# Key and value weights loaded as f32 on the queue of the rows and cast on two engines, with an earlier eviction order at the head of a decoder layer

### What is the reference?

```python
def decoder_layer(x, ...):
    xn = rms_norm(x, g_mix)              # 2048 columns
    z = xn @ w_in                        # q 1024, k 256, v 256 columns, conv and gates
...
    k = k.reshape(b, t, N_KV_HEADS, HEAD_DIM)
    v = v.reshape(b, t, N_KV_HEADS, HEAD_DIM)
...
    merged = jax.nn.sigmoid(gate_c) * y_conv + jax.nn.sigmoid(gate_a) * y_attn
    h = x + merged @ w_o
    hn = rms_norm(h, g_ffn)
    return h + (jax.nn.silu(hn @ w_gate) * (hn @ w_up)) @ w_down, ...
```

### Which lines change?

Both weights now come as f32 on SyncE's queue, the values' between tiles 1 and 2 and the keys' between tiles 3 and 4, with no waits between them. They land in slots 2 to 5 of the weights' ring; ScalarE casts one half of each into its slot and GpSimd the other. ScalarE copies turned tile i ahead of the square of tile i+2, instead of behind it; the squares' discarded output goes into the bf16 buffer of the same tile. `HEAD` puts the first two key products after tiles 3 and 4 (before: after tiles 5 and 6), the values of tile 1 after tile 2, and those of tile 4 and 5 after tiles 5 and 6 as before. The queries' weights wait for the casts in place of the bias tables.

```diff
--- before.py
+++ after.py
@@ -154,7 +154,6 @@
         NX = 6
         xt = [at(KB(x), [D], F32) for x in (40, 48, 112, 120, 128, 136)]
         xn_b = [at(KB(58) + i * 4096, [D], BF16) for i in range(3)]
-        xjunk = at(KB(70), [D], BF16)
         tt_b = at(KB(56), [383], BF16)
         tr_b = at(KB(56) + 768, [383], BF16)
         rel_h = at(KB(56) + 1536, [16], BF16)
@@ -165,8 +164,9 @@
         g_row = at(KB(136), [D], F32)
         ones = at(KB(144), [128], F32)
         lt_h = at(KB(74), [8, 128], BF16)
-
-        lt_l = at(W0 + 5 * 8192, [8, 128], BF16)
+        lt_l = at(KB(70), [8, 128], BF16)
+
+        raw = [at(W0 + (2 + 2 * i) * 8192, [4096], F32) for i in range(2)]
 
         L2 = KB(120)
         ubuf = at(L2, [TP + 2], F32)
@@ -228,7 +228,8 @@
         K0, V0, Q0, CV0, GC0, GA0 = 0, 256, 512, 1536, 4608, 6656
         W_V, W_K, W_Q, W_CONV, W_MRG, W_O = 0, 1, 2, 6, 22, 46
         p_v, p_q, p_cb, p_mg, p_wo, p_gu, p_dn = (sem("p_" + n) for n in ("v", "q", "cb", "mg", "wo", "gu", "dn"))
-        loads = [(1, p_v, 10)] * 2
+
+        loads = [(0, p_v, 10)] * 2
         loads += [(1, p_q, (n + 1) * 6) for n in range(4)]
         loads += [(1, p_cb, (n // 2 + 1) * 3) for n in range(16)]
         loads += [(1 + n % 3 // 2, p_mg, (n // 3 + 1) * 24) for n in range(24)]
@@ -263,6 +264,7 @@
         n_sq, n_rs, n_xb, n_tp, n_ev0, n_ev1 = (sem("n_" + n) for n in ("sq", "rs", "xb", "tp", "ev0", "ev1"))
         b_mm, b_cp, g_lt = sem("b_mm"), sem("b_cp"), sem("g_lt")
         g_one, p_g, a_g = sem("g_one"), sem("p_g"), sem("a_g")
+        ld_raw, g_cast, a_cast = [sem("ld_rawv"), sem("ld_rawk")], sem("g_cast"), sem("a_cast")
         p_st, v_st, p_k, a_k, v_k, v_v, a_kvo, a_q, v_z, g_z = (sem(n) for n in ("p_st", "v_st", "p_k", "a_k", "v_k", "v_v", "a_kvo", "a_q", "v_z", "g_z"))
         p_cc, p_ch, a_cc, a_t1, v_hal, v_u, v_s1, v_s2, v_a, v_uo = (sem("cv_" + n) for n in ("cc", "ch", "ac", "t1", "hal", "u", "s1", "s2", "a", "uo"))
         v_cst = sem("v_cst")
@@ -323,8 +325,8 @@
 
 
         HEAD = {-1: [("b", r) for r in range(4)], 0: [("b", 4), ("b", 5)], 1: [("b", 6), ("b", 7)],
-                2: [("b", 8), ("v", 0)], 3: [("v", 1), ("v", 2)], 4: [("v", 3)], 5: [("k", 0), ("v", 4)],
-                6: [("k", 1), ("v", 5)], 7: [("v", 6)], 8: [("k", 2), ("v", 7)],
+                2: [("b", 8), ("v", 0), ("v", 1)], 3: [("v", 2), ("k", 0)], 4: [("k", 1), ("v", 3)], 5: [("v", 4)],
+                6: [("v", 5)], 7: [("v", 6)], 8: [("k", 2), ("v", 7)],
                 9: [("k", 3), ("k", 4), ("k", 5), ("v", 8), ("v", 9)]}
         head_bank, head_read = {}, []
         for i in range(-1, 10):
@@ -375,21 +377,25 @@
                     e.wait_ge(n_xb, i - NX + 1)
                 e.dma_start(out=xt[i % NX], in_=x_ext[i * 128:(i + 1) * 128, :]).then_inc(x_in[i % NX], 16)
 
+            def raw_load(i, c0):
+                e.dma_start(out=raw[i].rearrange("p (k n) -> p k n", k=KC),
+                            in_=w_in[:, c0:c0 + 256].rearrange("(k p) n -> p k n", p=128)).then_inc(ld_raw[i], 16)
+
             e.dma_start(out=g_row[0:1], in_=g_mix).then_inc(c_g, 16)
             e.dma_start(out=rel[0:33], in_=rel_ext).then_inc(c_rel, 16)
             e.dma_start(out=tt[0:33], in_=ttab).then_inc(c_tt, 16)
             e.dma_start(out=tr[0:33], in_=trev).then_inc(c_tr, 16)
+            e.dma_start(out=ident_f, in_=ident_d).then_inc(c_id, 16)
             x_load(0)
-            e.dma_start(out=ident_f, in_=ident_d).then_inc(c_id, 16)
+            x_load(1)
+            raw_load(0, V0)
             e.dma_start(out=sink_bc, in_=bcast_rows(sinks, 128)).then_inc(c_sk, 16)
             e.dma_start(out=hsel, in_=hsel_d).then_inc(c_hs, 16)
             e.dma_start(out=hmask, in_=hmask_d).then_inc(c_hm, 16)
-            x_load(1)
-
-            e.wait_ge(w_in_sem[W_V], 16)
-            for i in range(2, 5):
-                x_load(i)
-            e.wait_ge(w_in_sem[W_K], 16)
+            x_load(2)
+            x_load(3)
+            raw_load(1, K0)
+            x_load(4)
 
             e.wait_ge(p_g, 1)
             for i in range(5, 10):
@@ -468,18 +474,20 @@
                                 in_=cv[q].rearrange("p (i u d) -> p i u d", i=2, u=2)[:, :, u, :]).then_inc(ld_v[q % NVB], 16)
 
             e.memset(ones[0:1], 1.0).then_inc(g_one, 1)
-            load(W_V, w_in, 0, KC, V0, 256)
             e.memset(lt_h[0:33].bitcast(F32), 0.0).then_inc(g_lt, 1)
             e.memset(lt_l[0:33].bitcast(F32), 0.0).then_inc(g_lt, 1)
 
             e.wait_ge(v_setup, 23)
             e.memset(vz.rearrange("p t i u c -> p (t i u c)").bitcast(F32), 0.0).then_inc(g_z, 1)
             e.memset(kz.rearrange("p i u t -> p (i u t)").bitcast(F32), 0.0).then_inc(g_z, 1)
-            e.wait_ge(x_in[3], 16)
-            load(W_K, w_in, 0, KC, K0, 256)
+            for i in range(2):
+                e.wait_ge(ld_raw[i], 16)
+
+                e.tensor_copy(out=wslots[i][:, 2048:4096], in_=raw[i][:, 2048:4096]).then_inc(g_cast, 1)
 
             e.wait_ge(x_in[9 % NX], 16 * 2)
-            e.wait_ge(b_mm, 9)
+            e.wait_ge(g_cast, 2)
+            e.wait_ge(a_cast, 2)
             for qp in range(4):
                 load(W_Q + qp, w_in, 0, KC, Q0 + qp * 256, 256)
 
@@ -595,14 +603,16 @@
                         bias_sample(bk)
                 elif kind == "k":
                     if n == 0:
-                        wait_load(W_K)
+                        e.wait_ge(g_cast, 2)
+                        e.wait_ge(a_cast, 2)
                     e0, ne = E3[n // 2]
                     e.wait_ge(n_ev0, (e0 + ne) // 128)
                     e.wait_ge(n_ev1, (e0 + ne) // 128)
                     group(bk[:, 0:ne], [(wk(W_K, KC)[:, k, n % 2 * 128:(n % 2 + 1) * 128], xnT[:, k, e0:e0 + ne]) for k in range(KC)]).then_inc(p_k, 1)
                 else:
                     if n == 0:
-                        wait_load(W_V)
+                        e.wait_ge(g_cast, 1)
+                        e.wait_ge(a_cast, 1)
                     e.wait_ge(n_ev0, n + 1)
                     e.wait_ge(n_ev1, n + 1)
                     if n >= 8:
@@ -940,7 +950,9 @@
         def _(e):
             def square(i):
                 e.wait_ge(x_in[i % NX], 16 * (i // NX + 1))
-                e.activation(out=xjunk, in_=xt[i % NX], func=AF.Square, accum_out=stat[:, i:i + 1]).then_inc(n_sq, 1)
+                if i >= 3:
+                    e.wait_ge(n_tp, i - 2)
+                e.activation(out=xn_b[i % 3], in_=xt[i % NX], func=AF.Square, accum_out=stat[:, i:i + 1]).then_inc(n_sq, 1)
                 e.wait_ge(n_sq, i + 1)
                 e.activation(out=stat[:, i:i + 1], in_=stat[:, i:i + 1], func=AF.Sqrt, scale=1.0 / D, bias=EPS).then_inc(n_rs, 1)
 
@@ -968,14 +980,23 @@
             e.activation(out=rel_j[0:33], in_=rel[0:33], func=AF.Square)
             e.wait_ge(p_g, 1)
             e.activation(out=g_bc, in_=psum[:, 0:4, :].rearrange("p b n -> p (b n)"), func=AF.Identity).then_inc(a_g, 1)
+            def cast(w):
+
+                e.wait_ge(ld_raw[w], 16)
+                e.activation(out=wslots[w][:, 0:2048], in_=raw[w][:, 0:2048], func=AF.Identity).then_inc(a_cast, 1)
+
             square(0)
-            for i in range(11):
+            for i in range(10):
+                if i in (1, 3):
+                    cast(i // 2)
                 if i + 1 < 10:
                     square(i + 1)
+                evict(i)
                 if i >= 1:
-                    evict(i - 1)
                     for kind, n in HEAD[i - 1]:
                         head_read_out(kind, n)
+            for kind, n in HEAD[9]:
+                head_read_out(kind, n)
 
 
             def queries(m, g):
```

### What did one profiled run look like?

One profiled execution on the slowest core, in us unless ns is written; L12 is line 12 of the kernel. 1 busy time (PEld: TensorE's weight loads), 2 busy tenths in 40 slices (PEclk: granted clock), 3 DMA queues, 4 the chain that ended last, 5 costly groups with the idle time before them and its releaser, 6 DMA issues.

```text
span 1958.8 us, 31599 instructions; the slowest of 8 cores (1948.7 to 1958.8 us)
## 1 busy us (share of the span) xinstructions
PE 1917.4 (98%) x12330; PEld 1009.6 (52%) x12528; DVE 735.5 (38%) x1423; ACT 372.3 (19%) x871; POOL 175.6 (9%) x201
## 2 busy tenths in 40 slices
PE   7899999999999999999999999999999999999998
PEld 6655565555555555445554545454545454544443
DVE  4446788622222222135105151515151424233236
ACT  3455455411111111123100000010000000000023
POOL 1221320100000010000010000000000000001000
PEclk9999999999999999999999999999999999999999
DMA  7994534555555584927184454535353544636224
GB/s 177 186 157 51 74 43 65 65 69 65 65 65 65 65 108 65 264 38 98 32 125 70 65 73 57 87 43 86 44 86 47 83 64 66 81 50 88 49 64 166
DMA packets 210171, 162.17 MB, mean 83 GB/s; under 512 B 15525, under 2 KB 194407, under 8 KB 206249
## 3 DMA queue, kind: packets, MB, share of 16 engines
q0 software_dynamic: 200448, 123.74, 47.0%
q1 hardware_dynamic: 9578, 36.39, 6.0%
HBM read 273.75 MB, written 14.03 MB: 147 GB/s over the span
## 4 chain that ended last, share of the span: by engine, by line
PE 94%; DMA 4%; issue 1%; ACT 1%; DVE 0%; DVEq 0%; SPq 0%; ACTq 0%; POOL 0%; POOLq 0%
PE psum L561 79%; PE psum L658 11%; DMA arena<-w_o 2%; DMA arena<-w_in 2%; DMA arena<-x_ext 1%; PE psum L743 1%; PE psum L732 1%; PE psum L715 1%; PE psum L870 0%; PE psum L631 0%; ACT arena L1031 0%; DVE arena L1499 0%; ACT arena L943 0%; PE psum L787 0%; PE psum L769 0%
## 5 line engine op out<-in xcount | busy, mean ns | idle before, releaser
L561 PE MATMUL psum<-arena 128*128 128x512 bf16 (+3 forms) x9584 | 1601.5, 327 | 18.0 <-ACT arena L949 6.7
L561 PEld LDWEIGHTS psum<-arena 128*128 128x128 bf16 x9744 | 823.6, 98 | 789.7 <-issue 12.4
L1464 DVE TENSOR_TENSOR arena<-arena,psum 128x512 bf16<-128x512 f32 (+1 forms) x132 | 73.2, 555 | 601.9 <-PE psum L561 601.9
L1474 DVE TENSOR_TENSOR arena<-arena,psum 128x512 f32<-128x512 f32 x360 | 246.4, 688 | 74.8 <-PE psum L561 73.9
L1108 ACT ACTIVATE arena<-psum 128x512 f32<-128x512 f32 (+1 forms) x132 | 64.9, 491 | 885.6 <-PE psum L561 885.6
L658 PE MATMUL psum<-arena 128*128 128x512 bf16 x986 | 230.2, 379 | 2.1 <-issue 0.2
L658 PEld LDWEIGHTS psum<-arena 128*128 128x128 bf16 x1024 | 95.8, 98 | 97.3
L1398 DVE TENSOR_TENSOR arena<-arena,psum 128x512 f32<-128x512 f32 (+1 forms) x48 | 26.6, 554 | 251.9 <-PE psum L561 251.9
L1076 ACT ACTIVATE arena<-psum 128x512 f32<-128x512 f32 (+1 forms) x96 | 47.2, 491 | 322.0 <-PE psum L561 321.3
L452 POOL DMA_DIRECT2D arena<-w_g x22 | 25.2, 1148 | 705.3 <-PE psum L561 705.3
L452 POOL DMA_DIRECT2D arena<-w_in x38 | 39.5, 1045 | 523.7 <-PE psum L561 333.6
(11 more groups left out here) (141 smaller groups left out, 720.1 us busy)
## 6 DMA issues: line engine op xcount, KB each, us to landing
arena<-w_in POOLq DMA_DIRECT2D x22, 1024.0 KB, 15.5
arena<-w_g POOLq DMA_DIRECT2D x22, 1024.0 KB, 10.2
arena<-w_u POOLq DMA_DIRECT2D x22, 1024.0 KB, 14.5
arena<-w_d POOLq DMA_DIRECT2D x22, 1024.0 KB, 8.0
arena<-x_ext SPq DMA_DIRECT2D x19, 1024.0 KB, 14.5
arena<-w_in POOLq DMA_DIRECT2D x16, 768.0 KB, 10.6
arena<-w_o POOLq DMA_DIRECT2D x8, 1024.0 KB, 31.4
y<-arena SPq DMA_DIRECT2D x8, 1024.0 KB, 3.9
```

Source lines behind the costliest of these rows:

```text
L561: ins = e.matmul(out, lhsT=l, rhs=r, start=(k == 0), stop=(k == last))
L1464: e.tensor_tensor(out=guT[j % 2][:, mi, r0:r0 + w], in0=sgl[it % NSG][:, 0:w], in1=bank((gate_bank[it] + 1) % 8)[:, 0:w], op=ALU.mult).the ...
L1474: e.tensor_tensor(out=hs, in0=hs, in1=bank(down_bank[g]), op=ALU.add).then_inc(v_dn, 1)
```

### What were the times without the change?

| | before |
|---|---|
| time, median of 3 runs | 1962.41 us (1961.78 to 1962.81) |
| the profiled execution | 1960.3 us |
| its span, slowest core | 1958.8 us (cores 1948.7 to 1958.8) |
| TensorE (PE) busy | 1917.4 us, 98% |
| chain that ended last: PE | 94% |
| chain: DMA | 4%, of it w_o 2%, w_in 2%, x_ext 1% |

### Did it help?

About level: a run takes 0.16% more time than it did.

| | before | after |
|---|---|---|
| time, median | 1962.43 us | 1965.47 us |
| ratio of the times, 95% interval | | 1.0016 (1.0009 to 1.0024) |
| span of the profiled execution, slowest core | 1958.8 us | 1963.2 us |
| TensorE: first turn of a tile, mean of 8 cores | 20.7 us | 26.7 us |
| end of the head, mean of 8 cores (latest) | 90.7 (93.8) us | 95.9 (97.0) us |

The kernel became slower by 0.16%, or 3 us. The metric goes by the slowest core and shows less than the cores lost: before, four cores had finished 6 to 10 us ahead of the slowest, and the mean span of the eight rose from 1953.9 to 1960.9 us. Both medians and the ratio come from more executions than the table ahead of the prediction, where the median was 1962.41 us. The end of the head is the start of TensorE's short turns of the convolution state, the first thing after the last value product.

What follows compares the result with a forecast made beforehand. TensorE bounds the whole span, but waiting transfers bound the first 53 us; ending the head near 84 instead of 93.4 us brings some 9 to 11 us to the end: 1952.5 us, range 1946 to 1960 us.

Steps and rivals of the forecast that it cites:

- the large transfers stop waiting for one another: Head, SyncE's queue: one file without round trips brings values' weights at 20 us, keys' at 36, tile 9 at 57.
- What follows the first key product: TensorE, head: 39.8 us, 1 us for tile 4's turn, 1 to 2 us for late tiles; head ends near 84 us.
- the 39.8 us: TensorE's products and turns left at 53.55 us in the kernel before, until the head ends at 93.36; taken as fixed.
- the first key product starts near 43 us: TensorE, head: start set by the copy of tile 3, which waits for the square of tile 4 (1.9 us).
- The strongest way to the other side: f32 weights at 20.7 us each, keys' near 58 us, head end near 105, kernel 1974 us; slower by over 0.2%: 0.06.
- The wait for tile 5: TensorE, head before: idles 6.7 us for the copy of turned tile 3, behind tile 5's square on ScalarE.

Runs made afterwards that it cites:

- The loads alone: Changed kernel with the product list HEAD and the order of ScalarE's copies put back, so only the two weights' loading is changed; 1965.60 us, 1.0002 to the kernel before.
- the orders alone: Kernel before with the new HEAD list and ScalarE's copy of tile i ahead of the square of tile i+2, weights and queue as before; 1959.73 us, ratio 0.9978.

### Why was the prediction wrong?

The forecast was 1952.5 us, about 10 us less than before; measured were 1965.47 us, 3.0 us more (ratio 1.0016, interval 1.0009 to 1.0024).

**The main cause of the measured loss is the place of the sinks' load.** The change left three small loads behind the 2 MB of the values' weights on SyncE's queue. VectorE reads the sinks ahead of scaling tile 0, and waited 15.68 us for them, to 22.0 us. TensorE's first turn began at 26.7 us in the mean of the cores, against 20.7 before. With those three loads put ahead of the weights, and nothing else changed, the ratio to the kernel before was 0.9996 (0.9986 to 1.0007): the loss was gone. Whether the late sinks lose this by themselves or only together with the new orders is open: with both orders put back and the sinks just as late (first turn at 29.4 us), the ratio was 1.0002 (0.9991 to 1.0014), which overlaps the interval of the whole change.

- **That the large transfers stop waiting for one another was right, and so were their times.** Forecast were 20 us for the values' weights, 36 for the keys' and 57 for the last tile; they were there at 21.8, 36.0 and 55.2 us on the slowest core. The last tile had come at 63.8 us before.
- **What follows the first key product came out right, in part by luck.** The forecast took the 39.8 us that TensorE needed in the kernel before, 1 us for a turn and 1 to 2 us for late tiles, which is 41.8 to 42.8 us; its end of the head, 84 us, is 1 to 2 us below its own sum. It took 42.2 us: from 54.2 us to 96.4 us on the slowest core. But two errors cancel. The 39.8 us held about 2.2 us of half clock, which the kernel after does not have there (3.57 us for a tile's value product that takes 1.91 at the full level, and 1.59 us for a turn that takes 1.06); and the waits for scaled tiles were 3.3 us instead of 1 to 2.
- **The step that failed is the one between: "the first key product starts near 43 us".** It was worked out from when tile 4 is loaded and tile 3 copied, as if TensorE then stood ready. It began near 54.2 us, 11 us late. TensorE first has bias products, turns 0 to 3 and the values of tiles 0 to 2 to do, at half the clock for the most part, and stands between them. From turn 0 to the first key product this took 27 us in the kernel after. With the three small loads put ahead it took 28 us, and the key product began near 50.2 us. Even a first turn at 20 us therefore leaves it at 47 to 48, and with the 42.2 us behind it the head ends near 90 us, some 3 us sooner than before. The gain of about 10 us was never there: it had been read off the end of a chain of transfers, behind which TensorE's own chain was only a few microseconds shorter.
- **The small loads of the queue were overlooked.** Of eight small loads, three had been put behind the large one in the diff. The sum held no term for them.
- **The strongest way to the other side was not what happened.** It supposed that the f32 weights move slowly. They did not; the loss came with fast transfers.
- **The wait for tile 5 was removed, as forecast, but its worth was paid back.** In the kernel before, TensorE stood 6.7 us until 53.55 us, and the half level was granted from 51 to 58 us on the slowest cores. From the first record of the full clock level to the end of the head took 49.5 us in the mean before, and 46.3 after, so 3.2 us were won. The full clock itself came at 49.6 instead of 41.2 us, so 8.4 were lost. On the core with the latest head the same sum is 5.5 won and 8.7 lost, and the difference of 3.2 us is close to the measured loss of 3.0.

The two halves of the change were also run apart. The loads alone gave 1.0002 (0.9991 to 1.0014), the orders alone 0.9978 (0.9967 to 0.9989). So the orders are worth about 4 us in the old kernel. There they remove the copy of turned tile 3 from behind the square of tile 5, which lands only at 50 us. In the changed kernel the tiles are early, that wait does not exist, and the same orders leave TensorE 3.3 us of waits at turns 7 and 8. With ScalarE's copies alone put back the two waits were 1.4 us, and with the list of products put back too they were gone. The new order of the copies holds the square of tile 7 behind the copy of turned tile 5, and the new list leaves TensorE only a turn and a value product per tile there, about 2.7 us. These waits and the half clock on one more value product (3.1 us instead of 1.8) are the likely reason why the sum of the halves (about -0.2%) is not what both together gave (+0.16%); no run parts them from the late sinks.

A second term that the sum put at nothing, ahead of the first key product, is TensorE's own stands. It stands at fixed places of its instruction stream, after 208 matmuls of the bias and again 125 or 250 matmuls on, for 3.2 and 2.0 us on the slowest core before and 4.7, 1.6 and 2.1 us on a core of the kernel with the three small loads put ahead. From 20 to 50 us the transfers took 99 to 100% of the DMA engines' time there, against 49 and 88% before (20 to 27 and 27 to 50 us); the stand after 208 matmuls lies ahead of that. The DMA queue of instructions moves 16 KB packets in the same trace, and the stands end with them: in the eight traces, TensorE stands 165 times between 14 and 56 us for more than 0.4 us with nothing to wait for that the profile shows, and each time it goes on 0.75 to 1.6 us after such a packet has ended. The Trainium skill, page "Runtime: NRT & Kernel Launch", section "Instruction fetch mechanics", says that instructions come in blocks of 256 by a DMA queue of the engine's own; 125 to 128 matmuls with as many weight loads are such a block, so the places agree. It calls the cost mostly hidden, which does not agree with 2 to 5 us here. Per core these stands add up to 5.4 us in the mean in the kernel before and 9.1 us with the new loads and the small ones ahead. In every kernel with the new loads they are 7.0 to 10.1 us, and in the three with the old ones 4.7 to 6.6. Compared at like places of the sinks, the new loads lengthen them by 2 to 5 us; that it is the full DMA engines that do so was not tested by itself.

A smaller part is open as well. Behind the head the kernel took 1863.2 us in the mean before and 1865.0 after. Cores that had the half level granted for 3.4 us, beginning between 822 and 826 us, at the end of a wait of 2.8 to 3.5 us for `w_o` or right behind it, took 1865.5 us or more, the others 1861.6 to 1864.0. One core of eight had it before and five after. The wait for `w_o` is longer where the head ended later: before, 0.7 to 1.8 us with heads at 87 to 89 us, and 2.7 to 2.9 us at 93 to 94 us; after, 1.2 to 2.0 us with heads at 94 to 95 us, and 2.8 to 3.5 us at 96 to 97 us. The fall of the clock is not the change's own: four to seven cores had one near there in each of the other six kernels, and in the kernel before with only the sinks' load moved it was four. Why is open.

### What carries over to other kernels?

When a large load is put on a queue, list every small load behind it and who reads it first: here 8 KB of sinks held up the first tile of work by 6 us. Before crediting earlier transfers with a gain, add up what the computing engine must do ahead of the point they release, at the clock it has there; if that chain is only a few microseconds shorter than the transfers', the rest of the gain does not exist. Count its stands for instructions too, 5 to 10 us in these heads. And try the halves of a mixed change apart, since an order that hides one wait can open another once the wait is gone.

### What was not expected of the hardware?

- SyncE itself stood: the issue of the small load took 9.22 us right behind a 2 MB load of 1 KB pieces, and 0.43 us ahead of it. With the small loads ahead the stand moved to the next loads in line: the issue of two tiles of rows then took 8.09 us. The small load landed 17.3 us after its issue began, against 10.0 us when put first. The Trainium skill, page "DMA: Bandwidth & Descriptors", section "Queues, rings and completion order", says that on each DMA engine the descriptors of a ring are consumed in order; the landing together with the weights, at 22.0 and 21.8 us, agrees with it.
- The full level of TensorE's clock came late wherever the early work was late: 7.7 us after turn 2 in the mean before, 9.3 after, 8.8 with the orders alone. Moving a value product ahead of turn 3 meant doing it at half the level (about 3.1 us instead of 1.8).
- A delay of 8 us at the first turn cost nothing measurable in the kernel before (0.9995, 0.9984 to 1.0006). The later work filled the gap before tile 5, and no core had the half level granted again behind it in the head.
- TensorE's stands of 0.4 to 7 us in the first 56 us, with nothing to wait for that the profile shows, each ended 0.75 to 1.6 us after a 16 KB packet of instructions (165 stands, eight traces).
